# Delta stage: VectorE's decay arguments, matrices and outputs on other levels, and the query products behind the solving ones

### What does this kernel compute?

```python
gc = jnp.cumsum(chunk(g), axis=-1)
diff = gc[..., :, None] - gc[..., None, :]
decay = jnp.where(causal, jnp.exp(jnp.where(causal, diff, 0.0)), 0.0)
kb = kc * bc[..., None]
a_mat = jnp.where(strict, jnp.einsum('bnhid,bnhjd->bnhij', kb, kc) * decay, 0.0)
rhs = jnp.concatenate([vc * bc[..., None], kb * jnp.exp(gc)[..., None]], axis=-1)
sol = lax.linalg.triangular_solve(jnp.eye(C, dtype=f32) + a_mat, rhs, left_side=True,
                                  lower=True, unit_diagonal=True)
u, w = sol[..., :dv], sol[..., dv:]
qk = jnp.einsum('bnhid,bnhjd->bnhij', qc, kc) * decay
q_dec = qc * jnp.exp(gc)[..., None]
k_dec = kc * jnp.exp(g_last[..., None] - gc)[..., None]

def step(S, xs):
    u_c, w_c, qd_c, qk_c, kd_c, gl_c = xs
    v_new = u_c - jnp.einsum('bhck,bhkv->bhcv', w_c, S)
    o_c = jnp.einsum('bhck,bhkv->bhcv', qd_c, S) + jnp.einsum('bhij,bhjv->bhiv', qk_c, v_new)
    S = S * jnp.exp(gl_c)[..., None, None] + jnp.einsum('bhck,bhcv->bhkv', kd_c, v_new)
    return S, o_c
```

### What was edited?

VectorE's `arguments` is split into two halves; for tile c the lower half stays on level 2, and the upper half goes to level 3. The matrix of c goes from level 3 to level 4, the arguments of d from level 4 to level 5. The output (`finish`) of tile a-2 goes from level 2 to level 3, behind the new values of b-2; that of b-2 now comes before the matrix of d. ScalarE's exponentials (`decays`) of c go from level 3 to 4, those of d from level 5 to 6. TensorE makes the query products of each tile behind that tile's solving products, where before both came ahead of the solves. No instruction is added or dropped.

```diff
--- before.py
+++ after.py
@@ -499,10 +499,8 @@
                                 sample_kv(1)
                         if l == 5 and p == 0:
                             sample_kv(3)
-                        if l == 6:
-                            query_pairs(a)
-                            if p == 0:
-                                sample_kv(5)
+                        if l == 6 and p == 0:
+                            sample_kv(5)
                         z_product(a, l)
                         z_product(b, l)
                         if p and l == 3:
@@ -534,13 +532,14 @@
                                 key_pairs(d)
                             if p == 0:
                                 sample_kv(4)
-                    query_pairs(b)
                     if p == 0:
                         sample_kv(6)
                     solve(a)
+                    query_pairs(a)
                     if p == 0:
                         sample_kv(7)
                     solve(b)
+                    query_pairs(b)
                 for t in (6, 7):
                     state_products(t)
                     value_products(t)
@@ -632,9 +631,9 @@
                                 act.activation(o_in[:, :, :].rearrange("p a b -> p (a b)"), o_bank[0:SAMP, :], ACT.Copy).then_inc(oin_ready, 1)
                             if more:
                                 rows_exp(c)
-                        if l == 3 and more:
-                            decays(c)
                         if l == 4:
+                            if more:
+                                decays(c)
                             if p:
                                 squares(b - 2)
                             else:
@@ -644,7 +643,7 @@
                                 sq.then_inc(oss_ready[1], 1)
                             if more:
                                 rows_exp(d)
-                        if l == 5 and more:
+                        if l == 6 and more:
                             decays(d)
                     fill_corner(a)
                     fill_corner(b)
@@ -741,17 +740,25 @@
                     dve.wait_ge(ring_done, n + 1)
                     return r_bank[n % 2]
 
-                def arguments(t):
+                def lower_arguments(t):
                     n, own, m = fill_at["gc", t], 4 * t, 1 if t == SAMPLE else 0
                     dve.wait_ge(er_ready, nth_front(t) + 1)
                     r = r_bank[n % 2]
                     for h in range(H):
                         dve.scalar_tensor_tensor(bm_of(t)[:, h, :], r[:, hd(h)], gc[:, own + h:own + h + 1], lim[:, 2 + m, :], ALU.subtract, ALU.max)
+
+                def upper_arguments(t):
+                    n, own, m = fill_at["gc", t], 4 * t, 1 if t == SAMPLE else 0
+                    r = r_bank[n % 2]
                     for h in range(H):
                         op = dve.scalar_tensor_tensor(dec_of(t)[:, h, :], r[:, hd(h)], gc[:, own + h:own + h + 1], lim[:, m, :], ALU.subtract, ALU.min)
                     dve.drain()
                     dve.sem_inc(arg_ready, 1)
                     dve.sem_inc(ring_free, 1)
+
+                def arguments(t):
+                    lower_arguments(t)
+                    upper_arguments(t)
 
                 def matrix(t):
                     r = ring_of("kk", t)
@@ -897,44 +904,45 @@
                                 new_state(a - 2)
                             if l == 3:
                                 new_values(b - 2)
+                                finish(a - 2)
                             if l == 4:
                                 new_state(b - 2)
                         if l == 1:
                             keys_out(a)
                             values_out(a)
                         if l == 2:
-                            if p:
-                                finish(a - 2)
                             values_out(b)
                             if more:
-                                arguments(c)
+                                lower_arguments(c)
                         if l == 3:
                             if more:
-                                matrix(c)
+                                upper_arguments(c)
                             if p == 0:
                                 spread(1)
                         if l == 4:
+                            if more:
+                                matrix(c)
                             keys_out(b)
                             if p == 0:
                                 sample_state(1)
                                 spread(2)
+                        if l == 5:
                             if more:
                                 arguments(d)
-                        if l == 5:
                             if p == 0:
                                 sample_state(2)
                                 sample_state(3)
                                 spread(3)
+                            if p:
+                                finish(b - 2)
                             if more:
                                 matrix(d)
-                            if p:
-                                finish(b - 2)
-                    scores_out(a)
                     if p == 0:
                         sample_state(4)
+                        sample_state(5)
+                    scores_out(a)
                     scores_out(b)
                     if p == 0:
-                        sample_state(5)
                         finish(SAMPLE)
                 for t in (6, 7):
                     new_values(t)
```

### What does the profiler show before the change?

How to read it: one execution, slowest core, us unless ns; L and a number is a source line. 1 busy time by engine, 2 the same in 40 slices (tenths; PEclk the granted TensorE clock), 3 DMA queues, 4 the chain that set the end, 5 groups by cost and what they waited for, 6 DMA issues and landing times. The chain is left out here.

```text
span 2708.5 us, 39490 instructions
## 1 busy us (share of the span) xinstructions
PE 2496.4 (92%) x15136; PEld 1802.0 (67%) x15136; DVE 1435.9 (53%) x2722; ACT 699.6 (26%) x1334; POOL 703.3 (26%) x613
## 2 busy tenths in 40 slices
PE   8999998899888999588869997899999999999999
PEld 5455555788544444355558785687888888888887
DVE  4565655466255564144336343368787788762132
ACT  3434422133245666233312113213000000000000
POOL 0001001122133443433304210025332332311540
PEclk9999998799899999799979999999999999999999
DMA  6011113212521111877644303332111111123344
GB/s 225 26 51 40 37 51 98 103 47 65 157 83 46 24 38 55 296 234 254 234 147 167 112 16 125 140 88 67 47 32 47 37 41 47 32 99 103 134 155 91
DMA packets 205101, 263.57 MB, mean 97 GB/s; under 512 B 58673, under 2 KB 135090, under 8 KB 204530
## 3 DMA queue, kind: packets, MB, share of 16 engines
q1 hardware_dynamic: 181730, 188.17, 22.1%
q0 software_dynamic: 16928, 60.96, 6.3%
q10 hardware_dynamic: 6256, 11.93, 1.4%
HBM read 227.38 MB, written 37.81 MB: 98 GB/s over the span
## 5 line engine op out<-in xcount | busy, mean ns | idle before, releaser
L3570 PE MATMUL tr_bank<-ahead_turned,ahead_main 128*128 128x272 f32 x1056 | 249.2, 392 | 0.0
L3631 PE MATMUL tr_bank<-tr_early,ahead_turned 128*128 128x272 f32 x1056 | 242.3, 392 | 0.0
L3570 PEld LDWEIGHTS tr_bank<-ahead_turned,ahead_main 128*128 128x128 f32 x1056 | 200.6, 190 | 41.4
L3631 PEld LDWEIGHTS tr_bank<-tr_early,ahead_turned 128*128 128x128 f32 x1056 | 200.6, 190 | 41.4
L1119 PE MATMUL front_wide<-front_w_nat,front_x 128*128 128x512 f32 (+1 forms) x576 | 224.2, 546 | 0.0
L1119 PEld LDWEIGHTS front_wide<-front_w_nat,front_x 128*128 128x128 f32 x576 | 109.4, 190 | 107.5 <-issue 95.7
L3316 POOL TENSOR_TENSOR tr_early<-tr_early,tr_small 128x1088 f32<-128x1088 f32 x22 | 54.8, 2492 | 382.0 <-DVEq L4110 382.0
L1103 PE MATMUL front_acc<-front_x,front_w_c 128*128 128x364 f32 (+1 forms) x480 | 150.5, 473 | 0.0
L1948 POOL TENSOR_SCALAR pa_s_win<-pa_s_win,pa_sums 128x640 f32<-128x640 f32 (+4 forms) x64 | 104.6, 1648 | 174.5 <-DVEq L2065 174.5
L1103 PEld LDWEIGHTS front_acc<-front_x,front_w_c 128*128 128x128 f32 x480 | 92.5, 193 | 56.9 <-issue 3.3
L2590 PE MATMUL ns_cc<-ahead_turned,ns_wab 64*64 64x256 f32 x2048 | 123.1, 401 | 3.5 <-issue 3.2
(11 more groups left out here) (614 smaller groups left out, 4835.7 us busy)
## 6 DMA issues: line engine op xcount, KB each, us to landing
ahead_main<-in_cache_kv SPq DMA_DIRECT2D x136, 256.0 KB, 4.2
ahead_turned<-in_w_down SPq DMA_DIRECT2D x40, 704.0 KB, 4.4
ahead_main<-in_w_up SPq DMA_DIRECT2D x44, 512.0 KB, 4.7
ahead_main<-in_cache_kv POOLq DMA_DIRECT2D x80, 256.0 KB, 4.5
ns_last<-in_cache_kv POOLq DMA_DIRECT2D x40, 256.0 KB, 4.7
ahead_main<-in_cache_memT POOLq DMA_DIRECT2D x2, 4096.0 KB
tr_early<-in_cache_memV POOLq DMA_DIRECT2D x2, 4096.0 KB
front_w_c<-in_w_chan SPq DMA_DIRECT2D x12, 512.0 KB, 3.6
```

What stands on the lines that cost most here:

```text
L3570: mm = pe.matmul(out[:, h, :], w[:, k, :], b[:, k, cols], start=(k == 0), stop=(k == KD // 2 - 1))
L3631: mm = pe.matmul(out[:, h, :], w[:, f_, :], b[:, f_, cols], start=(f_ == 0), stop=(f_ == FH - 1))
```

### How fast was the old version?

| | before |
|---|---|
| median of 3 runs | 2705.29 us (2699.35 to 2712.47) |
| profiled execution, time and span | 2710.26 us, span 2708.5 us |
| TensorE matmuls busy | 2496.4 us (92%) |
| VectorE busy | 1435.9 us (53%) |
| ScalarE busy | 699.6 us (26%) |
| delta stage, 490 to 548 us (first pair): TensorE, VectorE, ScalarE busy | 52.71, 30.43, 11.20 us; granted clock 0.74 |
| 548 to 597 us (mostly second pair) | 43.22, 31.18, 16.12 us of 49; clock 0.97 |
| 597 to 644 us (mostly third pair) | 43.55, 27.97, 17.21 us of 47; clock 1.00 |
| 644 to 690 us (fourth pair and tail) | 38.98, 24.21, 13.72 us of 46; clock 0.97 |

### Did it help?

Slower: a run takes 0.93% more time than it did.

The changed kernel takes 2730.82 us (median of 4 runs, 2726.53 to 2733.82) against 2705.38 us for the kernel before beside it: ratio 1.0093, 95% interval 1.0067 to 1.012. It is slower by some 25 us. The engines have the same work as before.

What follows compares the result with a forecast made beforehand. It took TensorE to set the delta stage's pace, waiting mainly where VectorE answers late. About +4.7 us for each middle pair, +4 last and +3 first made +16 us together: 2720 us predicted, range 2708 to 2734.

Steps and rivals of the forecast that it cites:

- Level 3 and 5 gains: Delta stage: TensorE's 1.69 us waits at levels 3 and 5 shrink, gaining about 1.2 and 1.7 us per middle pair.
- Output behind the new values: Second half of a-2's state products waits for new values, output and signals before the shared bank is free: about 2.4 us.
- Decay rows of d waiting for the matrix of c: The matrix of c follows level 4's state update; decay rows of d wait for its bank: about 1.5 us.
- 0.2 for less overlap: Level products in a middle pair overlap slightly less: +0.2 us.
- Exponentials ahead of the corner: Two exponentials of d enter ScalarE's queue before the corner completing the inverse, so solving starts 1.25 us later.
- Query products behind the solves: Query products leave the shadow of ScalarE's work; behind the solves they delay the next pair by about 2.2 us.
- About +4.7 us for each middle pair, +4 for the last, +3 for the first: Delta stage: net cost forecast for each tile pair, together +16 us.
- The way to the other side, 2695 us: Not slower if VectorE hides output and matrix and TensorE has other query gaps: two 1.69 us waits gained in three pairs.

Runs made afterwards that it cites:

- the decay part alone: Kernel before with only arguments split and moved, matrices and exponentials of c and d later, output of b-2 before d's matrix: 2714.24 us, ratio 1.0032.

### Why was the prediction right in direction, and short by some ten microseconds?

It forecast 2720 us (2708 to 2734) and slower as the likeliest; the kernel took 2730.8 us. The range held it; the sum was +16 us and the measured difference +25.

**The main cause.** The reordering gave back two short waits on TensorE, and in their place exposed other waits and work, behind which the granted clock also fell. In the third pair, from two traces, the VectorE waits of levels 3 and 5 that the change removes give back 3.2 us. Against that, the output placed behind the new values costs 2.0 us (a wait of 1.85), the decay rows that wait for a bank 1.8 us (a wait of 1.32), the exponentials ahead of the corner 1.2 us, and the query products behind the solves 1.9 us, where they lay in the shadow of ScalarE's work before. That is 3.7 us net. Another 4.3 us are lost because the matmuls behind two of these waits ran at the lower clock: 1.35 us behind the wait for the output, 2.95 us behind the wait for the corner. With useless matmuls put into just these two waits, the granted clock behind them rose from 0.59 and 0.50 to 1.00, the pair fell from 49.4 to 44.9 us, and the median of the kernel from 2730.8 to 2722.7 us.

By parts of the change: the query products alone made the kernel before 0.43% slower (0.25 to 0.61), the decay part alone 0.32% (0.15 to 0.48), and putting only the output back into the changed kernel brought the median down by 6.8 us. By medians the three are 9.9, 11.4 and 6.8 us, about 28 together, which agrees with the 25 within what the intervals allow. None of the three parts is a gain by itself.

**Level 3 and 5 gains, -1.2 and -1.7 us per middle pair: right.** The third pair shows -1.42 and -1.74.

**Output behind the new values, +2.4 us: right in mechanism and size** (+2.01 us up to the second half of the state products). Missing was what follows: these products and the key products behind them ran at a granted clock of 0.59, which added 1.35 us.

**Decay rows of d waiting for the matrix of c, +1.5, and 0.2 for less overlap: right.** The step shows +1.80 us with a wait of 1.32 us.

**Exponentials ahead of the corner, +1.25: right** (+1.20 us up to the first solve). With the exponentials alone put behind the corner, the wait fell from 2.13 to 1.10 us. But the median came down by only 1.8 us, and in both middle pairs the first solve still ran slowly (2.08 and 1.50 us in place of 1.06).

**Query products behind the solves, +2.2 us: the mechanism was right, the term was mis-sized.** From the first solve to the next pair the third pair took 8.50 us in place of 3.67, +4.83. With the waits filled it took 5.55, so 1.88 us are the products themselves and 2.95 us the lower clock. This is where the forecast fell short: it priced the products and the solves by rows at full clock, though solving would start later and the work that filled the time ahead of it was gone. The low clock was in view. The kernel before shows 0.74 in its first pair, where a product 2.43 us late took 1.97 us in place of 1.15:

```profile
520.68 1.97 PE L342 MATMUL delta_z<-delta_Y,delta_X 64*64 64x64 f32 x32 [2.43 <-DVE delta_Y L792]
```

**About +4.7 us for each middle pair, +4 for the last, +3 for the first.** Measured in the traces: +7.5 and +8.0, +3.9, +3.8. The last pair, which has no exponentials to wait for and kept its clock in that trace, came out as forecast, though its two terms in the forecast, 2.4 and 2.2, add to 4.6 and not to 4; the middle ones are short by the lower clock, without which the third pair would be at +3.7. The first pair's agreement proves little, since kernels that are the same there differ by 4 us.

**The way to the other side, 2695 us, did not come about.** The forecast allowed it if VectorE ran early enough to hide the output and the matrix and if TensorE had other gaps for the query products. TensorE waited 1.85 us for the output and 1.32 us for the matrix, and the query products took 1.88 us behind the solves even with the clock at 1.00.

How the 25 us divide between the parts stays known only to some microseconds: the interval of each measured time reaches 4 to 9 us to either side, and a clock that falls in one execution may stay up in another.

### What carries over to other kernels?

Work that lies in the shadow of another engine can cost nothing where it is, and all its length elsewhere (here the query products, 1.9 us a pair); before moving it, ask what the engine will do in its old place. Price a new wait on TensorE by its length and by the slower matmuls behind it, taken from rows that follow a wait of about that length in the same trace; give that part as a range, since here the same wait was followed by the lower clock in one pair and not in another. When an engine is freed from one wait by reordering a queue, follow every buffer that the reordered steps release: here the output bank, the ring bank and the corner each became the new wait.

### What did the runs show of the hardware?

The clock fell behind short waits, and not in the same way each time. Behind a wait of 1.85 us eight records took 1.57 us in pair 2 of the changed kernel and 1.16 us in pair 4; with the query products alone moved, behind 1.09 us the solves ran at 1.00 in pair 2 and at 0.52 in pair 4; with the decay part alone, behind 2.75 us the clock was 1.00 in pair 2 and 0.53 in pair 3. So the length of the last wait alone does not say whether the clock falls, and these runs do not settle what does.

A 32-bit matmul of 128x128 by 128x128 is two records in the trace: seven of them show as 14 and take 1.73 us, twelve as 24 and take 2.84 us.
